# Hybrid decoder block on eight cores: the halo rows of Mix kept on 16 partitions, rows turned by a diagonal of factors, and the token sums and identity products placed anew

**Profile.** One profiled execution on the slowest core, in us unless ns is written; L12 is line 12 of the kernel. 1 busy time (PEld: TensorE's weight loads), 2 busy tenths in 40 slices (PEclk: granted clock), 3 DMA queues, 4 the chain that ended last, 5 costly groups with the idle time before them and its releaser, 6 DMA issues.

```text
span 667.1 us, 10975 instructions; the slowest of 8 cores (660.2 to 667.1 us)
## 1 busy us (share of the span) xinstructions
PE 627.0 (94%) x4135; PEld 539.4 (81%) x4135; DVE 462.8 (69%) x1074; ACT 322.0 (48%) x623; POOL 16.6 (2%) x26
## 2 busy tenths in 40 slices
PE   5899999998999999999799975999999999999995
PEld 5788888887888677788686465999999999999884
DVE  4899985879873679364766884359877777876333
ACT  5775312434435332231456834238666665664155
POOL 1000120000000000200100000000000000000000
PEclk9899999998999999998899995979999999999998
DMA  7954263521457332455654778253655555553001
GB/s 200 260 164 113 59 171 116 173 81 33 158 131 231 98 83 70 123 170 138 160 197 129 181 221 307 33 210 119 220 204 222 216 211 218 182 184 118 1 1 63
DMA packets 49607, 99.49 MB, mean 149 GB/s; under 512 B 16471, under 2 KB 23577, under 8 KB 46404
## 3 DMA queue, kind: packets, MB, share of 16 engines
q1 hardware_dynamic: 48356, 98.27, 46.6%
q10 hardware_dynamic: 1200, 0.53, 0.3%
HBM read 90.33 MB, written 10.24 MB: 151 GB/s over the span
## 4 chain that ended last, share of the span: by engine, by line
PE 46%; DVE 2%; ACT 1%; DMA 1%; issue 1%; DVEq 0%; ACTq 0%
PE late_bank L94 12%; PE late_bank L96 12%; PE late_bank L95 12%; PE late_bank L1674 3%; PE late_bank L1710 2%; PE late_bank L1684 2%; PE late_bank L1672 1%; PE late_bank L1705 1%; PE late_bank L2140 1%; PE late_bank L2547 1%; DMA halo_rows<-whole_halo_mixed 1%; DMA whole_halo_row<-halo_rows 1%; PE late_bank L2570 0%; PE late_bank L2540 0%; ACT whole_part L1979 0%
## 5 line engine op out<-in xcount | busy, mean ns | idle before, releaser
L94 PE MATMUL late_bank<-late_x_hi,late_up_hi 128*128 128x258 f32 x352 | 100.7, 286 | 0.6 <-DVE late_x_lo L2452 0.6
L96 PE MATMUL late_bank<-late_x_hi,late_up_lo 128*128 128x258 f32 x352 | 99.7, 283 | 0.0
L95 PE MATMUL late_bank<-late_x_lo,late_up_hi 128*128 128x258 f32 x352 | 99.5, 283 | 0.0
L1014 ACT CAST proj_x_hi<-proj_x_raw 128x512 fp32r<-128x512 f32 (+1 forms) x72 | 43.5, 605 | 100.5 <-DMA proj_x_raw<-in_x_by_residue 53.0
L1183 DVE TENSOR_TENSOR proj_x_lo<-proj_x_raw,proj_x_hi 128x512 fp32r<-128x512 f32 (+1 forms) x72 | 48.4, 674 | 55.3 <-ACT proj_x_hi L1014 37.6
L2187 DVE TENSOR_TENSOR late_up_lo<-late_up_raw,late_up_hi 128x2048 fp32r<-128x2048 f32 x22 | 50.4, 2291 | 28.7 <-ACT late_up_hi L2183 28.7
L94 PE MATMUL proj_bank<-proj_x_hi,proj_w_hi 128*128 128x512 f32 (+1 forms) x160 | 63.5, 397 | 7.1 <-DVE proj_x_lo L1183 7.1
L94 PEld LDWEIGHTS late_bank<-late_x_hi,late_up_hi 128*128 128x128 f32 x352 | 67.0, 190 | 1.7 <-DVE late_x_lo L2452 0.9
L95 PEld LDWEIGHTS late_bank<-late_x_lo,late_up_hi 128*128 128x128 f32 x352 | 67.3, 191 | 0.7
L96 PEld LDWEIGHTS late_bank<-late_x_hi,late_up_lo 128*128 128x128 f32 x352 | 66.8, 190 | 0.0
L95 PE MATMUL proj_bank<-proj_x_lo,proj_w_hi 128*128 128x512 f32 (+1 forms) x160 | 60.7, 379 | 0.0
(11 more groups left out here) (403 smaller groups left out, 1475.9 us busy)
## 6 DMA issues: line engine op xcount, KB each, us to landing
late_up_raw<-in_ffn_w_up SPq DMA_DIRECT2D x22, 1024.0 KB, 7.0
late_down_lo_raw<-in_ffn_w_down SPq DMA_DIRECT2D x22, 512.0 KB, 3.3
proj_x_raw<-in_x_by_residue SPq DMA_DIRECT2D x32, 256.0 KB, 2.8
proj_x_raw<-in_x_by_token SPq DMA_DIRECT2D x32, 256.0 KB, 2.8
proj_w_raw<-in_w_in SPq DMA_DIRECT2D x23, 256.0 KB, 3.7
value_rows<-proj_v_rows SPq DMA_DIRECT2D x16, 256.0 KB, 4.4
late_v_far<-value_rows SPq DMA_DIRECT2D x1, 4096.0 KB, 18.7
whole_w_out<-in_w_out SPq DMA_DIRECT2D x8, 512.0 KB, 7.2
```

Source lines behind the costliest of these rows:

```text
L94: pe.matmul(out, left[0], right[0], start=first, stop=False, skip_group_check=onto_others)
L95: pe.matmul(out, left[0], right[1], start=False, stop=False, skip_group_check=onto_others)
L96: return pe.matmul(out, left[1], right[0], start=False, stop=last, skip_group_check=onto_others)
L1014: nc.scalar.copy(x_hi[:, slot, 0:width], x_raw[:, slot, 0:width]).then_inc(x_hi_ready, 1)
```

**Old kernel.**

- median of 3 runs: 669.28 us (668.34 to 742.87)
- the profiled execution's own time: 668.83 us
- its span on the slowest core: 667.1 us
- spans of the 8 cores: 660.2 to 667.1 us
- mean granted TensorE clock, by core: 0.965 to 0.975
- TensorE matmuls busy: 627.0 us, 94% of the span
- VectorE busy: 462.8 us, 69%
- ScalarE busy: 322.0 us, 48%

**Reference program.**

```python
def rms_scale(x):
    xf = x.astype(jnp.float32)
    return (xf * lax.rsqrt(jnp.mean(xf * xf, axis=-1, keepdims=True) + EPS)).astype(x.dtype)
...
def conv_ffn(x, w_up, conv_w, conv_b, w_down):
    h = x @ w_up
...
    val, gate = jnp.split(h, 2, axis=-1)
    return (jax.nn.gelu(gate) * val) @ w_down
...
        mix = jnp.concatenate([rms_scale(y_attn), rms_scale(y_sgu), rms_scale(y_ssm)],
                              axis=-1) * branch_norm_g[i]
        h = h + mix @ w_out[i]
        h = h + conv_ffn(rms_norm(h, norm_ffn_g[i]), ffn_w_up[i], ffn_conv_w[i],
                         ffn_conv_b[i], ffn_w_down[i])
```

**Modification.** The halo's mixed values stay on 16 partitions: their squares are summed over a position's eight heads by a product with a matrix of ones and zeros, and the halo is turned by a product with a diagonal of its factors. The two tiles are turned in the same way, by a product with a diagonal of factors in place of a scaling pass and a transpose. The eps is given to the square root as its bias. VectorE combines the halo ahead of tile 0's merge. The token sums run over the first seven squares added up by VectorE and the eighth, outside the main products; the identity products run before and behind them, and the first up step goes block by block over value and gate together. Some steps of the projection stage are moved by one. `keep_inputs` is the function removed from the feed-forward part.

```diff
@@ -584,7 +584,7 @@
...
         TURN_Y_AT, TURN_ROWS_AT, GLU_AT, SIDE_SQUARES_AT, SIDE_SUMS_AT, SIDE_EPS_AT = 21, 22, 23, 25, 26, 27
-        SIDE_INVERT_AT, SIDE_SPREAD_AT, SIDE_SCALE_AT, SIDE_HI_AT, SIDE_LO_AT = 28, 28, 29, 30, 31
+        SIDE_INVERT_AT, SIDE_SPREAD_AT, SIDE_SCALE_AT, SIDE_HI_AT, SIDE_LO_AT = 28, 28, 29, 30, 30
         QUERIES_AT, MASKS_AT = 25, 28
@@ -968,7 +968,7 @@
...
                     keys(c)
-                if c == 3:
+                if c == 4:
                     pe.wait_ge(ident_ready, 2)
@@ -1240,7 +1240,7 @@
...
                 S = parameters
-                if c == 2:
+                if c == 3:
                     S.spread_dt(dve)
...
@@ -1639,12 +1639,8 @@
...
         late.load_far(sp, 0, far_raw)
-        sp.wait_ge(late.halo_combined, 1)
-        sp.dma_start(halo_rows.rearrange("q (h d) -> (q h) d", d=HEAD), late.halo_mixed[:, :]).then_inc(late.halo_stored, DMA)
         tile, src, loaded = up.load(0)
         sp.dma_start(tile, src).then_inc(loaded, DMA)
-        sp.wait_ge(late.halo_stored, DMA)
-        sp.dma_start(late.halo_row[:, :], halo_rows).then_inc(late.halo_reloaded, DMA)
         late.load_input(sp)
...
@@ -1951,15 +1951,22 @@
...
     def row_of(t):
-        return late.halo_row[:, :] if t == "halo" else rows[:, t]
+        return rows[:, t]
     def stat_of(tile, t):
-        return tile[0:HALO, TILES:TILES + 1] if t == "halo" else tile[:, t:t + 1]
+        return tile[:, t:t + 1]
...
     def _(pool):
+        same = late.same_token.rearrange("p (q h) -> p q h", h=HEADS)
+        nc.gpsimd.memset(same, 1.0).then_inc(same_ready, 1)
+        pool.wait_ge(same_ready, 1)
+        nc.gpsimd.affine_select(out=same, in_=same, compare_op=ALU.is_ge, fill=0.0, base=0, pattern=[[-HEADS, HALO], [0, HEADS]], channel_multiplier=1).then_inc(same_ready, 1)
+        pool.wait_ge(same_ready, 2)
+        nc.gpsimd.affine_select(out=same, in_=same, compare_op=ALU.is_ge, fill=0.0, base=HEADS - 1, pattern=[[HEADS, HALO], [0, HEADS]], channel_multiplier=-1).then_inc(same_ready, 1)
         pool.wait_ge(late.far_loaded[0], 2 * DMA)
         nc.gpsimd.memset(late.ones[:, :], 1.0).then_inc(late.ones_set, 1)
@@ -1968,24 +1975,13 @@
...
         def take_mean(i, t):
-            row = row_of(t)
-            if t == "halo":
-                act.wait_ge(late.halo_reloaded, DMA)
-            else:
-                act.wait_ge(combined, t + 1)
-            if i:
-                act.wait_ge(mean_ready, i)
-            squares = late.squares[0:HALO].rearrange("p n t -> p (n t)") if t == "halo" else late.part[:, t].rearrange("p b h d -> p (b h d)")
-            nc.scalar.activation(squares[:, 0:AW], row, ACT.Square, scale=AW ** -0.5, accum_out=stat_of(late.mean, t)).then_inc(mean_ready, 1)
+            act.wait_ge(combined, t + 1)
+            squares = late.part[:, t].rearrange("p b h d -> p (b h d)")
+            nc.scalar.activation(squares[:, 0:AW], rows[:, t], ACT.Square, scale=AW ** -0.5, accum_out=stat_of(late.mean, t)).then_inc(mean_ready, 1)
         def root(i, t):
-            act.wait_ge(eps_added, i + 1)
-            nc.scalar.activation(stat_of(late.rms, t), stat_of(late.mean, t), ACT.Sqrt).then_inc(rms_ready, 1)
-        def scale(i, t):
-            row = row_of(t)
-            act.wait_ge(rstd_ready, i + 1)
-            nc.scalar.activation(row, row, ACT.Copy, scale=stat_of(late.rstd, t)).then_inc(scaled, 1)
+            act.wait_ge(mean_ready, t + 1)
+            nc.scalar.activation(stat_of(late.rms, t), stat_of(late.mean, t), ACT.Sqrt, bias=late.eps[:, :]).then_inc(rms_ready, 1)
@@ -1996,26 +1992,27 @@
...
         for t in range(TILES):
...
         nc.scalar.activation(late.halo_weight[:, :], late.halo_drop[:, :], ACT.Exp, scale=-1.0).then_inc(halo_weight_ready, 1)
+        act.wait_ge(late.halo_combined, 1)
+        nc.scalar.activation(late.halo[:, 0, 0:HEAD], late.halo_mixed[:, :], ACT.Square, scale=AW ** -0.5, accum_out=late.halo_mean[:, :]).then_inc(halo_squared, 1)
         late.load_far(act, 1, far_raw)
...
         nc.scalar.activation(late.warm[:, 0:1], late.weight[:, 0, 0, 0:1], ACT.Sqrt)
-        take_mean(0, "halo")
-        root(0, "halo")
-        scale(0, "halo")
+        act.wait_ge(eps_set, 1)
+        act.wait_ge(halo_summed, 1)
+        nc.scalar.activation(late.halo_rms[:, :], bank[7][0:HALO * HEADS, BANK - 1:BANK], ACT.Sqrt, bias=late.eps[0:HALO * HEADS, :]).then_inc(halo_rooted, 1)
         take_mean(1, 0)
...
         split_rows(0, "halo")
-        scale(1, 0)
         take_mean(2, 1)
...
         split_rows(1, 0)
-        scale(2, 1)
         split_rows(2, 1)
@@ -2075,11 +2072,18 @@
...
-        def invert(i, t):
-            dve.wait_ge(mean_ready, i + 1)
-            V.tensor_scalar(stat_of(late.mean, t), stat_of(late.mean, t), EPS, None, ALU.add).then_inc(eps_added, 1)
-            dve.wait_ge(rms_ready, i + 1)
+        def invert(t):
+            dve.wait_ge(rms_ready, t + 1)
             V.reciprocal(stat_of(late.rstd, t), stat_of(late.rms, t)).then_inc(rstd_ready, 1)
+            dve.wait_ge(rstd_ready, t + 1)
+            V.tensor_scalar(late.turning[:, HALO + t * P:HALO + (t + 1) * P], ident[:, :], stat_of(late.rstd, t), None, ALU.mult).then_inc(turn_ready, 1)
+        def invert_halo():
+            n = HALO * HEADS
+            dve.wait_ge(halo_rooted, 1)
+            V.reciprocal(late.halo_rstd[:, :], late.halo_rms[:, :]).then_inc(halo_inverted, 1)
+            dve.wait_ge(halo_inverted, 1)
+            V.tensor_scalar(late.halo_turning[:, :], ident[0:n, 0:n], late.halo_rstd[:, :], None, ALU.mult).then_inc(halo_inverted, 1)
@@ -2090,24 +2094,32 @@
...
+        V.memset(late.eps[:, :], EPS).then_inc(eps_set, 1)
+        def add_square(j):
+            dve.wait_ge(late.squared, j + 1)
+            if j > 1:
+                dve.wait_ge(late.square_added, j - 1)
+            V.tensor_tensor(late.squares[:, 0], late.squares[:, 0], late.squares[:, j], ALU.add).then_inc(late.square_added, 1)
         for t in range(TILES):
...
         halo_drops()
-        merge(0)
         combine_halo()
-        merge(1)
+        for t in range(TILES):
+            merge(t)
         for t in range(TILES):
...
         combine(0)
-        invert(0, "halo")
+        invert_halo()
         final_weights(1)
-        invert(1, 0)
+        invert(0)
         combine(1)
         split_rows(0, "halo")
-        invert(2, 1)
+        invert(1)
         split_rows(1, 0)
@@ -2116,29 +2128,48 @@
...
                 up.split_lo(nc, dve, 1)
+            if j >= 2:
+                add_square(j - 1)
...
         def turn(i, t):
-            dst, _ = turned_part(t)
-            pe.wait_ge(scaled, i + 1)
+            dst, cols = turned_part(t)
+            pe.wait_ge(turn_ready, t + 1)
             if t == 1:
                 pe.wait_ge(lo_ready, 1)
-            n = HALO if t == "halo" else P
             for k in range(MAIN):
-                mm = pe.transpose(dst[:, k], row_of(t)[:, k * P:(k + 1) * P], ident[0:n, 0:n])
+                mm = pe.matmul(dst[:, k], row_of(t)[:, k * P:(k + 1) * P], late.turning[:, cols], start=True, stop=True)
             mm.then_inc(transposed, 1)
-        for i, t in enumerate(SCALED):
-            turn(i, t)
+        def turn_halo():
+            dst, _ = turned_part("halo")
+            pe.wait_ge(halo_inverted, 2)
+            to = late.halo_turning.rearrange("p (q k e) -> p e k q", q=HALO, e=2)
+            for e in range(2):
+                mm = pe.matmul(dst[e * HEAD:(e + 1) * HEAD], late.halo_mixed[:, :], to[:, e], start=True, stop=True)
+            mm.then_inc(transposed, 1)
+        pe.wait_ge(same_ready, 3)
+        pe.wait_ge(halo_squared, 1)
+        pe.matmul(bank[7][0:HALO * HEADS, BANK - 1:BANK], late.same_token[:, :], late.halo_mean[:, :], start=True, stop=True).then_inc(halo_summed, 1)
+        turn_halo()
+        for t in range(TILES):
+            turn(t + 1, t)
         def sum_squares(j):
-            if j == 0:
-                pe.wait_ge(late.ones_set, 1)
-            pe.wait_ge(late.squared, j + 1)
             for t, first in enumerate((HALO, HALO + P, 0)):
-                late.summed = pe.matmul(bank[2][:, t:t + 1], late.squares[:, j, first:first + P], late.ones[:, 0:1], start=(j == 0 and t == 0), stop=(j == KC - 1),
-                                        skip_group_check=True)
+                mm = pe.matmul(bank[2][:, t:t + 1], late.squares[:, j, first:first + P], late.ones[:, 0:1], start=(j == 0 and t == 0), stop=(j > 0), skip_group_check=True)
+            return mm
+        def keep_inputs(k):
+            pe.wait_ge(late.added, k + 1)
+            for t in range(TILES):
+                out = bank[4 + t * late.D // BANK + k * P // BANK][:, k * P % BANK:k * P % BANK + P]
+                pe.matmul(out, late.inputs[:, k, HALO + t * P:HALO + (t + 1) * P], ident[:, :], start=(k * P % BANK == 0), stop=False, skip_group_check=True)
@@ -2146,13 +2177,17 @@
...
             late.side_product(pe, bank, j)
```

(65 more changed lines are left out.)

**Estimate beforehand.** TensorE was taken to bound most of the span. Gains of 2.6 (hand-over), 1.1 (main products), 1.3 (closing sum and spread), 3.5 (identity products) and 1 (clock) made 9.5 us; less half a microsecond for the projection: 660.3 us, range 656.5 to 665.

**After the run.** The kernel now needs 1.4% less time.

The changed kernel took 660.16 and 659.22 us; the ratio to the kernel before is 0.9859, with a 95% interval of 0.9831 to 0.9888. That is 1.4% faster, about 9.4 us. Two further executions (677.38 and 680.09 us) had one or both dies at a lower clock and are left out, as such executions are in every comparison here. The forecast was 660.3 us.

A forecast was written before the change was run, and what follows sets the result against it.

The forecast's parts named there:

- Up step: First up step: eight identity products of 0.44 us leave, 3.5 us at least, and 1 us counted for the clock.
- the clock: Spread and up step: products in the waits may hold the clock up, worth up to 3 us; 1 counted.
- VectorE's 0.75 us a block: Spread and up step: at full clock VectorE needs about 0.75 us a block, giving back part of the clock's gain.
- Closing wait: After the last main product: closing sum and spread end about 1.3 us sooner, with short sums and half the identity products behind.
- Main products: Inside the main products: two token sums of 0.56 us each leave, 1.1 us together.
- The hand-over from attention: From attention to Mix: main products start at about 407.1, not 409.67, a gain of 2.6 us; half clock stays.
- the halo's removed round trip: Hand-over: without transfers of 3.40 and 3.36 us, tile 0's square can start about 2.1 us earlier.
- the eps additions: Hand-over: the additions, about 0.2 us each, leave; part of the 2.6 us.
- the diagonal: Hand-over: a diagonal of 128 columns replaces a 0.72 us scaling of 512; part of the 2.6 us.
- Projection: Projection stage: the shifted side steps cost half a microsecond; stalling it was part of the slower case near 671 us.

**Why the prediction was right, and where its steps missed.**

The prediction gave 660.3 us (656.5 to 665) from 669.3. The kernel took 659.22 and 660.16 us, at a ratio of 0.9859, so direction, size and range held. Its steps held only in part, the errors cancelled, and that the total came so close was luck.

The main cause of the gain is the wait for the token factors and the up step behind it. TensorE's identity products moved out of the first up step into the wait ahead of it, the token sums became short, and the step goes block by block. From the last main product to the end of the first up step the mean of the cores went from 20.36 to 14.58 us, 5.8 us of the 9.0. With the identity products alone put back into the up step, that stretch took 18.04 us and the kernel 662.86 us. With value and gate in turn, in place of block by block, the up step took 8.35 us against 6.36 and the kernel 663.32 us.

**Up step: mechanism right, the clock's share too small.** The prediction counted 3.5 us for the identity products leaving and 1 us for the clock; measured 4.95 us. With the identity products in the wait and a second time in the step, the step took 9.12 us at full clock; with them in the step alone, 11.30 us, with the clock falling to 0.50. So the clock gives 2.2 us and the removed work 2.8. The new order of the blocks had no term of its own. While the identity products stood in the step it gave nothing (11.30 us against 11.31 before); once they had left, it gave 2.0 us. The prediction feared VectorE's 0.75 us a block as a loss. It was 0.73, and six products of 0.12 us just cover it.

Where the clock fell is more than a matter of idle time. Before the change, TensorE made its closing sums in 36 records of one column each, without a gap, and then idled for 1.6 us. On the slowest core the clock fell 0.5 us into that idle time. On five of the eight cores it fell 0.3 to 1.8 us before the last of these records ended, while TensorE was busy by every record. Busy time and clock of core 7, whose sums ran from 425.48 to 430.19 us:

```profile
428.00:430.00 2.00, 2.00 (x13) 2.00 (x12) 0.00 (x0) 0.00 (x0) 0.00 (x0) 0.60 0.69 193
```

After the change, with 128-column identity products around twelve one-column records, the same 1.6 us of idleness came at a clock of 1.00. On six cores it held through the up step; on two it fell within 0.2 us of the step's beginning, and the step took 7.49 us there instead of 5.99.

The Trainium skill, TensorE: Matmul & The Clock Gate, section "What's actually happening", says the array's clock is halved after idleness and whole after sustained activity, at 1.2 and 2.4 GHz. This case's traces agree on the two levels, but the fall on five cores came while TensorE was busy with one-column products, with no idle time before it, and there the measurement decides.

**Closing wait (last main product to first up product): the term of 1.3 us was mis-sized.** It measured 0.83. The short sums alone shorten it by 2.3 us (9.05 to 6.74, measured with the identity products put back in the step), but half of the identity products stands ahead of the sums, and all of them together cost 1.5 us there.

**Main products: 1.1 us forecast, 1.63 measured.** The two groups of sums taken out are 1.1 us. The main products run at half clock at first, for 4.46 us before and 3.79 us after, which is about 0.3 us more. What shortened that time, and the rest, isn't isolated.

**The hand-over from attention: the step that failed.** The prediction had the main products start 2.6 us earlier, from the halo's removed round trip, the eps additions and the diagonal. The stretch from the last side product to the first main product stayed at 13.3 us. Tile 0's rows were combined 4.53 us behind the last side product, against 3.47 before, and from there to the first main product it took 8.75 us, against 9.82: 1.1 us less, not 2.6. The prediction followed tile 0, whose square can start 2.1 us earlier. But the main products wait for tile 1, whose rows VectorE combines only after it has inverted tile 0's root. The chain of waits of the slowest core shows it, before and after:

```profile
402.73 0.16 DVE whole_rstd L2082
402.89 1.13 DVE whole_part L2057
404.05 0.70 DVE whole_attention_rows L2058
```

```profile
402.29 0.29 DVE whole_turning L2079
402.58 1.14 DVE whole_part L2054
403.74 0.70 DVE whole_attention_rows L2055
```

In the mean, tile 1's rows came 3.53 us behind tile 0's, against 4.88, a gain of 1.35 us; from there to the main products it took 5.23 us, against 4.94. Two things took away from the gain:

- The halo's waits on the SyncE queue had also held back two 1 MB loads. Before, the first started 1.5 to 2.7 us behind the issue of the far branch's transfer and the second after the halo's reload; without the waits they start 1.0 and 1.5 us behind it. That transfer's time from issue to landing was 5.01 us before and 5.77 after in the mean, up to 8.08. One execution of each kernel doesn't settle that rise, as five other kernels with the same queue gave 5.05 to 5.76. But the loads do delay it: with them held until it landed, it took 4.15 us and the stretch fell to 12.13.
- The diagonal was counted as a saving, as it replaces a scaling of 0.72 us. It takes VectorE 0.29 us, ahead of tile 1's combining. And a tile's four products of float32 values take eight records and 2.08 us at the lower clock, where the four transposes took four and 1.12. With scaling and transposes put back for the tiles, it took 8.04 us from tile 0's rows to the first main product, not 8.75.

The Trainium skill, TensorE: Matmul & The Clock Gate, section "Terms", calls transpose mode four times faster for float32. In this case's traces the ratio of a tile's turn is 2.08 to 1.12, or 1.9, and the measurement decides.

The two together are about 1.9 us, and they weren't taken back in one kernel; the rest of the missing 2.6 us stays open. What the round trip was worth by itself wasn't tried alone, nor was the eps or VectorE's combining of the halo ahead of tile 0's merge. With the diagonal taken back, from tile 0's rows to the first main product the rest saves 9.82 - 8.04 = 1.8 us.

**Projection: wrong sign.** The moved steps were charged with half a microsecond of loss. With them alone put back the kernel took 664.00 us, ratio 0.9946 against 0.9859, and the cores' mean rose by 1.9 us. They don't shorten TensorE's waits in sum; on one core they split one of 2.8 us into 1.5 and 2.0. The mean clock between 24 and 32 us stays at 0.93 or more in place of 0.77, of which 0.4 to 0.8 us of full-clock time is lost again up to 48 us. That leaves 0.6 to 1.5 us for the clock; the rest of the 1.9 isn't explained.

So a failed hand-over (forecast 2.6 us, found 0) was made up by the projection (forecast -0.5, found +1.6 in the profiled pair), the main products (1.1, found 1.6) and the up step (4.5, found 4.95), less the closing wait (1.3, found 0.8).

**What to carry to other kernels.**

Price a filled wait twice: once for the work that leaves the busy stage, once for the clock that holds in that stage (here 2.8 and 2.2 us); and take off what it adds to the wait itself (here 1.5). When two chains meet, follow the one that ends last (here tile 1's) before you count a gain on the other. Before taking a wait off a DMA queue, look at what stands behind it in the queue: here 2 MB of loads moved up into a short transfer that ended last. Where a product by a diagonal is to replace a scaling and a transpose of float32 values, compare TensorE's records of both first.

**What the runs showed of the hardware.**

- A gap-free stream of one-column products didn't keep the clock up: before the change it fell on five of eight cores 0.3 to 1.8 us before the stream ended, and its 36 records took 4.73 us on core 7, where it fell earliest, against 3.92 on core 3. With 128-column products mixed in it stayed at 1.00 through the wait and the up step on six cores, and fell at the end of the wait or the start of the step on two.
- A fall of the clock cost nothing where TensorE waited for VectorE: with value first and then gate the up step took 8.35 us both on four cores at 1.00 and on four with a mean of 0.80.
- With some side steps of the projection moved by one, idle time of TensorE between 14 and 64 us was no shorter in sum (2.9 to 3.6 us in the mean of the cores, against 2.8 and 2.9), but the clock fell between 24 and 32 us on 13 of 48 cores (six kernels), against 13 of 16 in the two kernels without the moves. On 14 of the 48 it fell between 42 and 45 us instead.
- Small transfers beside large ones landed at widely different times: 4 transfers of 132 KB took 3.95 to 4.44 us to their first tile's landing alone, and 3.95 to 8.24 us (six kernels) with two 1 MB loads issued within 2 us behind them.
